# Background modulation sums: TensorE's partition sums against accumulating DMAs through DRAM

**Trace summary.** The page is one execution under the profiler, slowest core; times in us unless marked ns, Lnnn a source line. Parts: engine busy times, 40 slices in busy tenths (PEclk is TensorE's granted clock), DMA queues, the critical chain, the costliest instruction groups (busy, mean ns, idle before and its releaser), DMA issues.

```text
span 1580.9 us, 19506 instructions
## 1 busy us (share of the span) xinstructions
PE 1549.0 (98%) x7602; PEld 1255.2 (79%) x7602; DVE 1162.6 (74%) x1799; ACT 607.4 (38%) x934; POOL 2.2 (0%) x9
## 2 busy tenths in 40 slices
PE   5899999999999999999999999999999999999998
PEld 3567888788888888888888788888888888888886
DVE  4443878897787789686887787768676868575865
ACT  4122434343353344452333454343433424343642
POOL 0000000000000000000000000000000000000000
PEclk9899999999999999999999999999999999999999
DMA  9996344553545365335776344545444454252554
GB/s 326 355 368 205 106 143 142 187 160 111 155 152 169 90 201 167 122 103 191 234 245 222 111 155 145 177 153 175 148 144 152 144 173 146 94 173 81 159 179 142
DMA packets 177352, 269.02 MB, mean 170 GB/s; under 512 B 12534, under 2 KB 111024, under 8 KB 176588
## 3 DMA queue, kind: packets, MB, share of 16 engines
q1 hardware_dynamic: 170464, 256.55, 50.6%
q10 hardware_dynamic: 6796, 11.22, 2.2%
HBM read 265.60 MB, written 2.12 MB: 169 GB/s over the span
## 4 chain that ended last, share of the span: by engine, by line
PE 85%; DVE 7%; DMA 4%; SPq 1%; ACT 1%; issue 1%; ACTq 0%; DVEq 0%
PE bank L1175 66%; PE bank L1637 5%; DVE ada_w L1690 3%; DMA ada_w<-in_ada_w 2%; PE bank L1351 2%; PE bank L1107 1%; DVE w_lo L1665 1%; DMA u<-in_ctx 1%; DMA u<-in_ada_w 1%; PE bank L1260 1%; PE bank L1218 1%; PE bank L1261 1%; PE bank L1262 1%; PE bank L1407 1%; PE bank L1409 1%
## 5 line engine op out<-in xcount | busy, mean ns | idle before, releaser
L1175 PE MATMUL bank<-w_lo,acts_hi 128*128 128x512 f32 x1536 | 605.5, 394 | 1.8 <-ACT work L802 0.6
L1175 PE MATMUL bank<-w_hi,acts_lo 128*128 128x512 f32 x1536 | 598.3, 390 | 0.0
L1175 PE MATMUL bank<-w_hi,acts_hi 128*128 128x512 f32 x1536 | 598.2, 389 | 0.0
L642 ACT ACTIVATE w_hi<-w_raw 128x1024 fp32r<-128x1024 f32 (+1 forms) x296 | 304.6, 1034 | 618.9 <-PE bank L1175 536.1
L1665 DVE TENSOR_TENSOR w_lo<-w_raw,w_hi 128x1024 fp32r<-128x1024 f32 (+1 forms) x296 | 350.1, 1192 | 173.3 <-ACT w_hi L642 172.8
L1175 PEld LDWEIGHTS bank<-w_lo,acts_hi 128*128 128x128 f32 x1536 | 288.4, 188 | 71.8 <-issue 11.5
L1175 PEld LDWEIGHTS bank<-w_hi,acts_lo 128*128 128x128 f32 x1536 | 288.3, 188 | 60.7
L1175 PEld LDWEIGHTS bank<-w_hi,acts_hi 128*128 128x128 f32 x1536 | 288.6, 188 | 57.0
L1690 DVE SCALAR_TENSOR_TENSOR ada_w<-ada_w,silu_p 128x1024 f32<-128x1024 f32 x210 | 261.5, 1281 | 37.2 <-DMA ada_w<-in_ada_w 34.2
L1175 PE MATMUL bank<-acts_hi,w_lo 128*128 128x512 f32 x208 | 83.8, 403 | 1.7 <-DVE w_lo L1665 1.7
L1175 PE MATMUL bank<-acts_lo,w_hi 128*128 128x512 f32 x208 | 82.1, 395 | 0.0
(11 more groups left out here) (227 smaller groups left out, 1519.7 us busy)
## 6 DMA issues: line engine op xcount, KB each, us to landing
ada_w<-in_ada_w SPq DMA_DIRECT2D x144, 512.0 KB, 4.4
w_raw<-in_diff_w_in SPq DMA_DIRECT2D x256, 256.0 KB, 3.1
w_raw<-in_gla_w_in SPq DMA_DIRECT2D x64, 512.0 KB, 4.3
u<-in_ada_w SPq DMA_DIRECT2D x32, 512.0 KB, 8.6
w_raw<-in_gla_w_out SPq DMA_DIRECT2D x32, 512.0 KB, 4.2
w_raw<-in_diff_w_out SPq DMA_DIRECT2D x32, 512.0 KB, 4.7
w_raw<-in_gla_w_in SPq DMA_DIRECT2D x40, 256.0 KB, 3.7
w_raw<-in_gla_w_in SPq DMA_DIRECT2D x48, 128.0 KB, 3.4
```

Source lines behind the costliest of these rows:

```text
L642: act.activation(w_hi[:, s, :, 0:w], raw[:, s, :, 0:w], ACT.Copy).then_inc(w_hi_ok, 1)
L1175: last = pe.matmul(bank[b][:], a, w, start=(k == 0 and i == 0), stop=(k == NK - 1 and i == 2))
```

**Starting point.**

| what | us |
|---|---|
| three runs | 1578.64, 1585.06, 1584.68; median 1584.68 |
| span of the profiled execution | 1580.9 (the execution that the trace is of) |
| TensorE matmul busy | 1549.0 (98%) |
| VectorE busy | 1162.6 (74%) |
| ScalarE busy | 607.4 (38%) |
| GpSimd busy | 2.2 (0%) |
| projection matmuls, share of the chain that ended last (line 1175) | 66% |
| VectorE's background products (line 1690), 210 | 261.5 busy, 1281 ns each |

**Computes.**

```python
def adaln(cond, w, b):
    m = jax.nn.silu(cond) @ w + b          # w: 2048 x 6144 for each layer
    return jnp.split(m, 3, axis=-1)        # shift, scale, gate

for i in range(2):
    shift, scale, gate = adaln(c, ada_w[i], ada_b[i])
    shift_c, scale_c, gate_c = adaln(c_ctx, ada_w[i], ada_b[i])
    h = rmsnorm(x, norm_w[i]) * (1.0 + scale[:, None]) + shift[:, None]
    hc = rmsnorm(ctx, norm_w[i]) * (1.0 + scale_c) + shift_c
    ...                                    # layer 0: gated linear attention; layer 1: differential attention
    x = x + gate[:, None] * y
```

**Patch.** Halves 4 and 5 (layer 1's scale) stay as they were. For the other six, GpSimd issues nine DMAs in series: partitions 64 to 127 of `ada_acc` are stored to DRAM, partitions 0 to 63 are added to them, the 64 rows in DRAM are folded to two in five accumulating steps, and the last two rows are added to the bias in DRAM. The next half's first product waits for the second of these DMAs. Layer 1's shift columns are loaded from DRAM, one element per partition and column, and the gates' rows are broadcast from there as before.

```diff
+FIRST_HALF, LAST_HALF = 2 * SCALE1, 2 * SCALE1 + 1
+SUM_AT = {i: WEIGH_AT[NK * i + NK - 1] - (0 if i == LAST_HALF else 2) for i in (FIRST_HALF, LAST_HALF)}
...
+def folded(i, folds=FOLDS):
+    return 16 * (FOLDS * sum(n not in SUM_AT for n in range(i)) + folds)
...
@@ GpSimd
+            def fold_half(i):
+                conds, half = 2 if i < 2 * GATE1 else 1, slice(i % 2 * HALF_COLS, (i % 2 + 1) * HALF_COLS)
+                rows = fold_dram[:, 0:conds]
+                pool.wait_ge(weighed, NK * (i + 1))
+                pool.dma_start(rows, ada_acc[P // 2:P, 0:conds]).then_inc(fold, 16)
+                pool.wait_ge(fold, folded(i, 1))
+                pool.dma_start(rows, ada_acc[0:P // 2, 0:conds], accum_op=ALU.add).then_inc(fold, 16)
+                pool.wait_ge(fold, folded(i, 2))
+                for n, left in enumerate((32, 16, 8, 4, 2)):
+                    pool.dma_start(rows[0:left], rows[left:2 * left], accum_op=ALU.add,
+                                   max_dma_last_dim=4 * HALF_COLS).then_inc(fold, 16)
+                    pool.wait_ge(fold, folded(i, 3 + n))
+                if i // 2 == SHIFT1:
+                    total = shift_dram[:, half]
+                else:
+                    total = gate_dram[0 if i // 2 == GATE0 else 1, 0:conds, half]
+                for row in range(2):
+                    pool.dma_start(total, rows[row], accum_op=ALU.add, max_dma_last_dim=4 * HALF_COLS).then_inc(fold, 16)
+                    pool.wait_ge(fold, folded(i, 8 + row))
...
@@ ScalarE
+            def shift_columns():
+                act.wait_ge(fold, folded(2 * SHIFT1 + 1))
+                for m in range(2):
+                    act.dma_start(mod[:, 2, :, m], shift_dram[m].rearrange("(k p) -> p k", p=P),
+                                  allow_slow_non_contiguous=True).then_inc(shift_in, 16)
...
                 split(j + OUT0, 4)
+                if j == 2:
+                    shift_columns()
                 load_residual(j)
...
@@ TensorE: background sums
-                for i in range(HALVES):
+                for i in SUM_AT:
                     if SUM_AT[i] == at_:
                         half_sums(i)
-                if at_ in COLUMNS_AT:
-                    column_sum(COLUMNS_AT[at_])
...
@@ VectorE: weigh(m)
+                elif k == 0 and i - 1 in SUM_AT:
+                    dve.wait_ge(half_sum, i - FIRST_HALF)
                 elif k == 0:
-                    dve.wait_ge(half_sum, i)
+                    dve.wait_ge(fold, folded(i - 1, 2))
```

More of the change, by code:

```diff
@@ L89 @@
 WEIGH_AT = weigh_table()
[L90 to L99, removed]
+FIRST_HALF, LAST_HALF = 2 * SCALE1, 2 * SCALE1 + 1
+SUM_AT = {i: WEIGH_AT[NK * i + NK - 1] - (0 if i == LAST_HALF else 2) for i in (FIRST_HALF, LAST_HALF)}
+SUM_OUT = SUM_AT[FIRST_HALF] + 4
+FOLDS = 9
+def folded(i, folds=FOLDS):
+    return 16 * (FOLDS * sum(n not in SUM_AT for n in range(i)) + folds)
 GROUPS = ((0, 2, 0, 4), (2, 2, 4, 8), (4, 4, 8, 16), (8, 4, 16, 24), (12, 4, 24, 32))
@@ L237, in build @@
         ada_rows = sb("ada_rows", [P, CW])
-        gate_sums = sb("gate_sums", [P, CW])
         u_at = -(-nc.sbuf_base // 32) * 32
@@ L374, in build @@
         half_sum, half_out = sem("half_sum"), sem("half_out")
-        gate_b_in = sem("gate_b_in")
+        fold, bias_in, shift_in = sem("fold"), sem("bias_in"), sem("shift_in")
         d2_ok = sem("d2_ok")
@@ L417, in build @@
         gate_dram = nc.dram_tensor("gate_dram", (2, 2, D), F32, kind="Internal").ap()
-        gate_out, gate_in, gate1_in = sem("gate_out"), sem("gate_in"), sem("gate1_in")
+        shift_dram = nc.dram_tensor("shift_dram", (2, D), F32, kind="Internal").ap()
+        fold_dram = nc.dram_tensor("fold_dram", (P // 2, 2, HALF_COLS), F32, kind="Internal").ap()
+        gate_in, gate1_in = sem("gate_in"), sem("gate1_in")
         x1_ok = sem("x1_ok")
@@ L443, in build @@
         block = ctx.enter_context(nc.Block())
-        CONSTS = 3 * 16 + 5
+        CONSTS = 3 * 16 + 4
         @block.sync
@@ L487, in modulation_tile @@
                     .then_inc(tile_in[m % 2], 16)
[L489 to L495, removed]
             sp.dma_start(ident[:], io["ident"]).then_inc(ident_in, 16)
@@ L560, in gla_head @@
                     sp.wait_ge(logit_ok, h * 4)
-                else:
-                    sp.wait_ge(const_in, CONSTS)
-                    gate_biases(0)
                 for row in range(0, P, G_RANK):
@@ L602, in _ @@
             out0(3, k_and_v(0))
-            sp.wait_ge(gate_out, 8 * 16)
-            gate_biases(1)
             for h in range(0, A_HEADS - 1):
@@ L626, in _ @@
             pool.memset(silu_p[:, :, 2:32], 0.0).then_inc(const_in, 1)
-            pool.memset(gate_sums[:], 0.0).then_inc(const_in, 1)
+            for layer, cond in ((0, 0), (0, 1), (1, 0)):
+                pool.dma_start(gate_dram[layer, cond:cond + 1], io["ada_b"][layer:layer + 1, 2 * D:3 * D])\
+                    .then_inc(bias_in, 16)
+            for cond in range(2):
+                pool.dma_start(shift_dram[cond:cond + 1], io["ada_b"][1:2, 0:D]).then_inc(bias_in, 16)
+            def fold_half(i):
[17 more added lines that the diff above has]
+                    pool.wait_ge(fold, folded(i, 8 + row))
+            pool.wait_ge(bias_in, 16 * 5)
+            for i in range(HALVES):
+                if i not in SUM_AT:
+                    fold_half(i)
         @block.scalar
@@ L642, in split @@
                 act.activation(w_hi[:, s, :, 0:w], raw[:, s, :, 0:w], ACT.Copy).then_inc(w_hi_ok, 1)
-                for i in BY_ACT:
-                    if SUM_OUT[i] == c * PAIRS + p:
-                        half_rows(i)
+                if SUM_OUT == c * PAIRS + p:
+                    half_rows()
             def splits(c, ps):
@@ L701, in first_highs, with half_rows @@
                     act.activation(hi[:, k, :], xT[:, k], ACT.Copy).then_inc(hi_ok, 1)
[L703 to L707, removed]
+            def half_rows():
+                act.wait_ge(half_sum, 1)
+                act.wait_ge(mod_sum, STARTS)
                 act.activation(ada_rows[:], bank[7][:], ACT.Copy).then_inc(half_out, 1)
@@ L847, in load_residual @@
                     act.dma_start(u[:, t, cols], src[(t % 2) * P:(t % 2 + 1) * P, cols]).then_inc(xres_in, 16)
[L849 to L855, removed]
             def gate_rows(j):
-                act.wait_ge(gate_out, 8 * 16)
+                act.wait_ge(fold, folded(2 * GATE0 + 1))
                 for cond in range(2):
@@ L864, in gate1_rows @@
             def gate1_rows():
-                act.wait_ge(gate_out, 12 * 16)
+                act.wait_ge(fold, folded(2 * GATE1 + 1))
                 act.dma_start(gate1, gate_dram[1, 0].partition_broadcast(P)).then_inc(gate1_in, 16)
-            act.wait_ge(half_out, 2)
-            gates_out(0, 2)
+            def shift_columns():
[3 more added lines that the diff above has]
+                                  allow_slow_non_contiguous=True).then_inc(shift_in, 16)
             split(OUT0, 4)
@@ L893, in high1 @@
                 act.wait_ge(x1s_ok[m], k + 1)
+                if (m, k) == (0, 0):
+                    act.wait_ge(shift_in, 32)
                 x = slice(m * 2 * P, (m + 1) * 2 * P)
@@ L1045, in _ @@
                 attention_head(h, True)
[L1046 to L1049, removed]
+                if h == A_HEADS - 1:
                     gate1_rows()
@@ L1122, in half_sums @@
                 pe.wait_ge(weighed, NK * (i + 1))
[L1123 to L1129, removed]
+                pe.wait_ge(u_ok, NT * G_HEADS)
+                pe.wait_ge(ada_taken, STARTS)
+                if i == LAST_HALF:
+                    pe.wait_ge(half_out, 1)
+                for m in range(2):
                     for b in range(2):
@@ L1135, in half_sums, with column_sum @@
                 last.then_inc(half_sum, 1)
-            def column_sum(sums):
-                pe.wait_ge(half_out, 2 * sums + 2)
-                pe.wait_ge(u_ok, NT * G_HEADS)
+            def column_sum():
+                pe.wait_ge(half_out, 2)
                 for n in range(4):
@@ L1341, in gate_logits @@
                 pe.wait_ge(uT0_ok, 4 * h)
-                pe.wait_ge(half_out, sum(at_ < (3 * h + 1) * PAIRS for at_ in SUM_AT))
                 pe.wait_ge(u_ok, h * NT)
@@ L1362, in unit_scores @@
                 pe.wait_ge(til_ok, h * 4 + (n + 1))
-                if n == 0:
-                    pe.wait_ge(half_out, sum(at_ < (3 * h + 1) * PAIRS + 5 for at_ in SUM_AT))
                 back, first = n < 2, n == 0
@@ L1400, in head_outputs @@
                 pe.wait_ge(d2_ok, h + 1)
-                pe.wait_ge(half_out, sum(at_ < (3 * h + 3) * PAIRS for at_ in SUM_AT))
                 for t in range(NT):
@@ L1487, in late_transposes @@
                     elif i == 0:
-                        pe.wait_ge(ada_taken, STARTS + 2)
+                        pe.wait_ge(ada_taken, STARTS + 1)
                     else:
@@ L1523, in last_out0 @@
```

(23 more changed lines are left out.)

**Estimate beforehand.** TensorE was taken to set the end, busy 1549.0 of 1580.9 us. About 8 us of sums saved less about 3 us of stalls gave 5 us off 1584.68: 1579.5 us, range 1570 to 1593.

**Effect.** The kernel now needs 0.52% more time.

The changed kernel takes 1590.68 us (median of 7 executions, 1581.14 to 1594.79) against 1582.64 us (7 executions, 1577.19 to 1585.06): a ratio of 1.0052, 95% interval 1.0035 to 1.0069. It is slower by half a per cent, some 8 us.

What follows compares the result with a forecast made beforehand.

Steps and rivals of the forecast that it cites:

- 8 us of TensorE's sums saved: Work taken off TensorE's stream: six halves' sums, about 7 us, and one of two column sums, 0.95 us.
- 2 to 4 us of stalls: VectorE's waits that get through to TensorE at the heads' ends, allowed 2 to 4 us in all.
- a half's sums: Sums between two TensorE projection matmuls starting 1.32 us apart, neighbours 0.22 us; a half costs about 1.1 us.
- The two transfers: Store and accumulating store, 512 KB each, before VectorE's next half: at least 9 us, 12 to 14 if accumulation reads its target.
- four boundaries: Places between halves where VectorE would stand 7 to 11 us, waiting for the store and the accumulating store.
- the ring of weight pairs: Ring of four weight pairs, which with idle time would hide most of VectorE's standing, all but 2 to 4 us.
- idle time behind one boundary (3.0 us): VectorE's 3.0 us of idle after the second half's first product, which started 2.3 us after the first half was done.
- The strongest opposite case: Boundary stalls reach TensorE nearly whole, or scattered load delays weights: 20 us or more against 8, 1597 us; slower by over 0.5%: 0.22.
- the scattered 4-byte load of the shift columns: Load ahead of the residual rows on one queue, expected to fit behind several projection pairs; might hold up the weights.

**Why the prediction was wrong.**

The prediction was 1579.5 us, 5 us under the 1584.68 us then known for the kernel before, as 8 us of TensorE's sums saved less 2 to 4 us of stalls. Measured: 1590.68 us, 8 us over the kernel before (1582.64), ratio 1.0052 (1.0035 to 1.0069).

**The main cause** is VectorE's wait for the store and the accumulating store before it may start the next half. It made VectorE late at the ends of the linear-attention heads, where TensorE needs a bank emptied; TensorE stood idle there, 9.8 us in the trace, and then ran at half clock for some microseconds. With that wait alone taken away, by a second accumulator and with all bytes of the folds still moved, the kernel took 1577.8 us, ratio 0.9987 (0.9968 to 1.0007), 0.65% or 10 us less than the changed kernel. With the wait put into the kernel before, its sums kept, it took 1591.7 us, ratio 1.006. With the wait made two DMAs longer the changed kernel took 1609.7 us, ratio 1.0185.

**What the change removes was sized about right.** The prediction put a half's sums at about 1.1 us of TensorE's stream, six halves and a column sum at some 8 us. With the wait gone and three of VectorE's products moved behind the last head's end, 1570.9 us was measured, ratio 0.994 (0.9917 to 0.9964), about 9.5 us under the kernel before; the move alone did nothing there (0.9997).

**The wait itself was sized about right.** The two transfers were put at 9 us at least and 12 to 14 us if the accumulation reads its target. From the first one's issue to VectorE's start they took 10.9 us at the first boundary between halves (285.80 to 296.68 us) and 12.7 us at the third (558.88 to 571.61). VectorE was to stand for 7 to 11 us at four boundaries; it stood for 9.6, 6.4 and 5.6 us at three.

**The step that failed** is that the ring of weight pairs and VectorE's idle time would hide all but 2 to 4 us; in the trace 9.8 us of waits reached TensorE, and half clock behind them. The prediction had read idle time behind one boundary (3.0 us) and behind none of the others. At the last head's end there was none to spare: VectorE's products and tile loads fill the 25 us up to it, and TensorE already waited 0.15 us there in the kernel before. The first product of the half started 2.2 us later than before (571.61 us in place of 569.38), and the delay came through whole: VectorE took 25.0 us from there to its last split in either kernel, so the folds' traffic did not slow it, and the matmul behind it began at 598.61 in place of 596.31. TensorE, ahead of its old schedule by then, waited 7.1 us. That is the second error of the same step: time saved on TensorE before a point that VectorE sets is not saved. It is waited away. With the second accumulator alone 3.8 us were still waited there, and only 2 us of gain were left; three products of 2.5 us moved behind that point set the rest free.

**A cost that the sum did not have** is the clock. In the trace it was at half, 0.50 granted, from 595 to 601 us behind the 7.1 us wait, and at 1.00 before and after. The Trainium skill's page "TensorE: Matmul & The Clock Gate", section "Part 1: The HAM clock gate", says that the clock is throttled by default and that activity releases it; the trace agrees, with 0.50 behind a wait and 1.00 in the stretches of steady work. The clock is most of what the times show. Over seven executions of the changed kernel the span was 1588.0 us in the mean and span times clock 1571.5; over ten of the kernel before, 1579.3 and 1570.3. So at full clock the changed kernel is only some 1 us longer: the 8 us saved were waited away. The other 7 to 8 us of the 8.7 are time lost to the lower clock, 16.6 us against 9.0 (span less span times clock). With the wait gone and the three products moved the loss was 8.8 us, as in the kernel before; with the wait made longer it was 24.9 us. In the trace of the changed kernel, its quickest execution, half clock for 6 us or more behind the 7.1 us wait and for 3 us behind the 2.6 us one cost some 5 us, as the mean clock of 0.72 from 306 to 312 us and 0.62 from 594 to 603 us gives; the kernel before kept full clock in its traces from 84 us to its last microseconds. Where the other 2 to 3 us lie is open: the start differs from execution to execution of either kernel (from 70 to 84 us the clock was 0.63 in one trace of the kernel before, and 1.00 in another and in that of the changed kernel).

**The strongest opposite case** of the prediction named the right mechanism, stalls that reach TensorE nearly whole, and priced it at 20 us or more of waits and 1597 us. That was too high: the trace has 9.8 us, and the second of the three boundaries cost TensorE no wait. Its other half, that the scattered 4-byte load of the shift columns holds up the weights, was wrong: the two loads landed in 6.6 us and nothing waited for them. The folds' 7.9 MB of traffic cost no time that can be measured either: the kernel with the second accumulator and the three products moved has all of it and gained 9.5 us, more than the 8 us of sums.

**What to carry to other kernels.**

Before work is taken off the busiest engine, find the points between there and the end where another engine is just in time (here a wait of 0.15 us gave one away): time saved ahead of such a point is lost unless that engine is made earlier too. When a sum moves from an engine to DMAs, give the buffer a second copy, so that nothing waits for the transfers. And price a wait on TensorE with the lower clock behind it: compare span times granted clock as well as times, to tell which of the two a loss is.

**What the runs showed of the hardware.**

A wait of TensorE's of 2.64 us, with little other work around it, was followed by half clock in the changed kernel (0.50 from 308 to 311 us); one of 2.55 us at the same head's end, in the kernel before with the wait alone put in, was not (1.00 from 310 to 318 us). A store of 512 KB from SBUF to DRAM issued by GpSimd took 5.0 us, and the same amount accumulated onto it 7.1 us in the chain at the third boundary; each later, smaller fold step still took 2.4 to 5.2 us in the median, 5.2 us for 128 KB and 2.7 for 8 KB, so nine in series are long even where the last of them move little: 35.9 us from the first one's issue to the ninth one's for the first half (285.8 to 321.7 us), 27.4 us for the last half, with one condition and half the bytes (1365.6 to 1393.0 us).
